# Gated attention: the place of an eviction, of the masks and of a weight split in the first four tiles

### What does this kernel compute?

```python
def gla_mixer(h, w_in, w_gate_f, bias_gate_f, w_gate_b, bias_gate_b, out_gain, w_out):
    proj = h @ w_in
    q, k, v, r, zf, zb = jnp.split(proj, cuts, axis=-1)        # 4 heads, key dim 128, value dim 256
    log_af = jax.nn.log_sigmoid(zf @ w_gate_f + bias_gate_f) / B_GATE_TAU
    log_ab = jax.nn.log_sigmoid(zb @ w_gate_b + bias_gate_b) / B_GATE_TAU
    o_f = gla_chunk(q, k, v, log_af, strict=False)
    o_b = flip(gla_chunk(flip(q), flip(k), flip(v), flip(log_ab), strict=True))
    o = rms_norm(o_f + o_b, out_gain) * jax.nn.silu(r)
    return o @ w_out

def gla_chunk(q, k, v, log_a, strict):                          # chunks of 64 tokens
    b = jnp.cumsum(log_a, axis=3)
    q_t, k_t, k_end = q * jnp.exp(b), k * jnp.exp(-b), k * jnp.exp(b_last - b)
    attn = jnp.where(mask, jnp.einsum("bhncd,bhnsd->bhncs", q_t, k_t), 0.0)
    ...
```

### Which lines change?

On ScalarE, in step 3, the eviction of tile 3 and the high split of the weights of tile 5 now come before `log_gate(1)`; before, they came after it. On VectorE, `masks_of_gla()`, which sets up the buffers for the masked copies, moves from step 3 into step 2, between the first gate's bias and its scan. And the low split of the weights of tile 5 (`lo_of` in step 3) now comes before `gate_sums(1)`, the second scan, instead of after it. No instruction is added or left out.

```diff
@@ ScalarE @@
                     log_gate(0)
                 elif i == 3:
                     exps(0)
-                    log_gate(1)
                 elif i == 4:
                     exps(1)
...
                     evac(scale=float(P) ** -0.5 if kind == "q" else 1.0)
                 if i < 24:
                     hi(2, D)
-                if 1 <= g < 4 and at in (0, 2):
+                if i == 3:
+                    log_gate(1)
+                elif 1 <= g < 4 and at in (0, 2):
                     log_gate(2 * g + at // 2)
@@ VectorE @@
                 if i == 2:
                     biased(0)
+                    masks_of_gla()
                     gate_sums(0)
                 elif i == 3:
-                    masks_of_gla()
                     biased(1)
-                    gate_sums(1)
...
                 if i < 24:
                     lo_of(3 if late else 2, D)
+                if i == 3:
+                    gate_sums(1)
```

### What does the profiler show before the change?

How to read it: one execution, slowest core, us unless ns; L and a number is a source line. 1 busy time by engine, 2 the same in 40 slices (tenths; PEclk the granted TensorE clock), 3 DMA queues, 4 the chain that set the end, 5 groups by cost and what they waited for, 6 DMA issues and landing times.

```text
span 3546.6 us, 45935 instructions
## 1 busy us (share of the span) xinstructions
PE 3509.2 (99%) x17180; PEld 2842.1 (80%) x17180; DVE 2071.5 (58%) x3438; ACT 1300.6 (37%) x2116; POOL 63.8 (2%) x122
## 2 busy tenths in 40 slices
PE   9999999999999999999999999999999999999999
PEld 7777777888876788888888777888888887778887
DVE  5777776666866567685334757433543347673334
ACT  5555554322343332233323444323332334443222
POOL 0000000000000000000000000000000000000000
PEclk9999999999999999999999999999999999999999
DMA  4222222656511265652333222323323332223232
GB/s 145 82 68 78 75 69 102 217 197 212 165 60 54 92 210 193 205 189 93 97 95 95 79 67 75 97 98 96 96 88 99 97 93 79 67 70 103 94 102 78
DMA packets 142102, 387.35 MB, mean 109 GB/s; under 512 B 21680, under 2 KB 63024, under 8 KB 141936
## 3 DMA queue, kind: packets, MB, share of 16 engines
q1 hardware_dynamic: 127024, 306.65, 27.0%
q0 software_dynamic: 14912, 78.52, 6.5%
HBM read 382.11 MB, written 2.10 MB: 108 GB/s over the span
## 4 chain that ended last, share of the span: by engine, by line
PE 93%; DVE 4%; issue 2%; ACT 1%; DMA 0%; SPq 0%; DVEq 0%; ACTq 0%
PE psP L1108 25%; PE psP L1113 25%; PE psP L1109 25%; PE psP L1258 3%; PE psP L1265 3%; PE psP L1259 3%; PE psS L1321 1%; PE psM L1627 1%; PE psS L1604 1%; PE psS L1487 1%; PE psS L1290 1%; PE psS L1303 0%; PE psS L1471 0%; PE psS L1309 0%; PE psS L1615 0%
## 5 line engine op out<-in xcount | busy, mean ns | idle before, releaser
L1108 PE MATMUL psP<-h_hi,w_hi 128*128 128x512 f32 x2664 | 1053.4, 395 | 5.3 <-ACT h_hi L717 2.2
L1109 PE MATMUL psP<-h_hi,w_lo 128*128 128x512 f32 x2664 | 1039.1, 390 | 0.0
L1113 PE MATMUL psP<-h_lo,w_hi 128*128 128x512 f32 x2664 | 1029.3, 391 | 0.0
L1720 DVE TENSOR_TENSOR w_lo<-raw,w_hi 128x1024 fp32r<-128x1024 f32 (+1 forms) x465 | 557.7, 1199 | 402.2 <-ACT w_hi L674 395.6
L680 ACT ACTIVATE ybuf<-psP 128x512 f32<-128x512 f32 (+1 forms) x401 | 239.4, 597 | 1205.3 <-PE psP L1113 1203.5
L1108 PEld LDWEIGHTS psP<-h_hi,w_hi 128*128 128x128 f32 x2664 | 501.0, 188 | 127.4 <-issue 26.1
L1113 PEld LDWEIGHTS psP<-h_lo,w_hi 128*128 128x128 f32 x2664 | 498.7, 188 | 108.6 <-DVE h_lo L1801 5.0
L1109 PEld LDWEIGHTS psP<-h_hi,w_lo 128*128 128x128 f32 x2664 | 501.3, 188 | 99.5
L674 ACT ACTIVATE w_hi<-raw 128x1024 fp32r<-128x1024 f32 (+1 forms) x465 | 480.7, 1034 | 97.2 <-PE psP L1113 97.2
L1108 PE MATMUL psP<-a_hi,w_hi 128*128 128x512 f32 x1248 | 486.5, 390 | 1.2 <-ACT a_hi L1061 1.2
L1109 PE MATMUL psP<-a_hi,w_lo 128*128 128x512 f32 x1248 | 485.9, 389 | 0.0
(11 more groups left out here) (333 smaller groups left out, 3534.4 us busy)
## 6 DMA issues: line engine op xcount, KB each, us to landing
raw<-in_gu SPq DMA_DIRECT2D x264, 512.0 KB, 3.3
adaw<-in_ada POOLq DMA_DIRECT2D x96, 768.0 KB, 5.8
raw<-in_down SPq DMA_DIRECT2D x96, 448.0 KB, 3.3
raw<-in_down SPq DMA_DIRECT2D x48, 512.0 KB, 3.6
raw<-in_qkv SPq DMA_DIRECT2D x40, 512.0 KB, 3.7
raw<-in_mix_in SPq DMA_DIRECT2D x34, 512.0 KB, 3.2
raw<-in_qkv SPq DMA_DIRECT2D x64, 256.0 KB, 3.0
raw<-in_wo SPq DMA_DIRECT2D x32, 512.0 KB, 3.3
```

What stands on the lines that cost most here:

```text
L1108: nc.tensor.matmul(psP[:, s, :], hi, rhs[0](kt), start=(n == 0), stop=False)
L1109: nc.tensor.matmul(psP[:, s, :], lo, rhs[0](kt), start=False, stop=False)
L1113: mm = nc.tensor.matmul(psP[:, s, :], w_hi[:, s, kt * P:kt * P + P], rhs[1](kt), start=False, stop=(n == K - 1))
L1720: v.tensor_tensor(w_lo[:, s, 0:cols], raw[:, s, 0:cols], w_hi[:, s, 0:cols].bitcast(F32), ALU.subtract)\
```

### How long did it take before?

| | |
|---|---|
| median of 3 runs | 3547.13 us |
| lowest, highest | 3547.12, 3547.46 us |
| profiled execution | 3548.39 us |
| its span | 3546.6 us |
| TensorE matmul busy (PE) | 3509.2 us, 99% |
| VectorE busy (DVE) | 2071.5 us, 58% |
| ScalarE busy (ACT) | 1300.6 us, 37% |
| mean granted TensorE clock | 0.996 |

### What was expected?

TensorE, busy for 99% of the span, was taken to bound the kernel. Wait 3.8 plus low clock 2.7 less 0.2 of remaining idle gave 6.3 us off, so 3540.8 us, range 3539.6 to 3543.6.

### Did it help?

Run time stayed within half a per cent, down by 0.17%.

| | before | after |
|---|---|---|
| median | 3546.4 us (20 runs) | 3540.43 us (20 runs) |
| lowest, highest | 3544.83, 3547.82 us | 3538.12, 3541.8 us |
| profiled execution | 3548.39 us | 3540.36 us |
| its span | 3546.6 us | 3538.6 us |

The ratio is 0.9983, 95% interval 0.9977 to 0.999: 6.0 us less, 0.17%.

The account below looks back on a forecast made before the run.

Parts of the forecast that it names:

- The wait: First value tile's transposes, inside tile 4: TensorE's idle 3.79 us shrinks to 0.1 or 0.2 us.
- The low clock behind the wait: The 5.60 us behind the wait at granted clock 0.51: about 2.7 us of lost matmul time come back.
- The masks fit into a hole on VectorE: The masks (1.3 us) go into a 2.10 us VectorE hole; second bias comes earlier, no work added.
- Just in time at the second value tile: In the second value tile, eviction until about 1000.2, transposes wanted about 1000.3; up to 0.3 us of new wait.
- The sum: Whole kernel: 3.8 + 2.7 - 0.2 = 6.3 us off, 0.18% of the time; no other stage changes.
- The strongest way to a slower kernel: Second gate's chain 4 us late, wait and low clock return in tile 5: 13 us against 6, about 3554; slower 0.04.

Follow-up runs that it names:

- ScalarE's half alone: Kernel before with only tile 3's eviction and the high weight split moved ahead of the second gate's functions, VectorE's order old; 3539.58 us beside 3546.07, ratio 0.9982.
- 13 matmuls: Kernel before with 13 unread 128x320 matmuls put in front of the first value tile's transposes, eviction still late; 3547.19 us beside 3546.07, ratio 1.0001.

### Why was the prediction right?

The main cause of the 6.0 us (3546.4 to 3540.43, ratio 0.9983, interval 0.9977 to 0.999) is the order of two pieces of work on ScalarE. Before, three functions of the second gate, which had to wait for biased logits, stood ahead of the eviction of tile 3, the first value tile. TensorE idled for 3.79 us at that tile's transposes, which stand inside tile 4, and its clock was low behind the wait. With the eviction alone moved ahead of those functions, and VectorE's order left as it was, the kernel took 3539.58 us beside 3546.07, ratio 0.9982 (0.9973 to 0.9991), and the stretch from the last matmul of tile 3 to the last of tile 4 took the 6.14 us of the changed kernel instead of 12.43.

- **The wait, predicted to shrink from 3.8 us to 0.1 or 0.2.** Right: in the changed kernel's trace the transposes come 0.17 us later than matmuls otherwise follow each other. The eviction started 0.43 us after the last matmul; 0.4 had been forecast.
- **The low clock behind the wait, predicted to cost 2.7 us and to go.** Right in kind, and nearly in size. In the 5.60 us behind the wait the granted clock was 0.51, the level of 1.2 GHz, after an idle TensorE; in the changed kernel it is 1.00 throughout. With the eviction as late as before but the idle time filled by 7 matmuls whose result nobody reads, the clock stayed at 1.00 and the stretch took 9.90 us: 2.53 us are the clock's, 3.76 the wait's. The kernel then took 3543.7 us beside 3546.62 (ratio 0.9992, 0.9983 to 1.0001), which fits but does not show it by itself. The forecast's 2.7 is 5.60 x 0.49, and 2.53 was measured. The Trainium skill, "TensorE: Matmul & The Clock Gate", section Terms, prices time at the lower level at its length times one minus the granted share; by these numbers this case agrees.
- **The masks fit into a hole on VectorE.** Right: the hole ahead of the first scan shrank from 2.10 to 0.85 us, and the first scan did not move (it starts 2.53 us ahead of tile 3's last matmul before, 2.50 after). What it buys is small. With ScalarE's half alone the second value tile's transposes came 0.28 us late, with the masks moved too they came on time; the medians do not show this 0.3 us. With the masks and the low split moved and the eviction left late, the wait fell by 1.37 us to 2.42, and the kernel took 3543.75 us beside 3546.07 (ratio 0.9992, 0.9983 to 1.0001).
- **Just in time at the second value tile, with up to 0.3 us of a new wait.** Right: its eviction ended 7.65 us after tile 3's last matmul (at 998.23; the forecast's 1000.2 was 7.6), and the transposes started at 998.56 without a wait.
- **The sum, 6.3 us.** The trace gives 12.43 - 6.14 = 6.29 us for the stage, and the medians 6.0. That the sum fits to 0.01 us is luck: it had 3.6 us for the wait (3.8 - 0.2) where 3.76 was measured, and 2.7 for the clock where it was 2.53, and the two misses cancel. So is part of the fit of the time: 3540.8 us was counted from 3547.13, the median of three runs; from 3546.4, the median of twenty, the same sum gives 3540.1, and 3540.43 was measured. The two profiled spans differ by 8.0 us, of which 2.02 arose before the first changed instruction, mostly from low-clock stretches of different length in the first 40 us.
- **The strongest way to a slower kernel**, the second gate's chain some 4 us later than reckoned, did not come: the second scan ended 5.87 us after tile 3's last matmul, against 5.8 in the forecast.

One piece of the reading was wrong without touching the sum. The text ahead of the forecast has the weights split in step 3 as those of tile 5. They are tile 6's, because the eviction moves the ring's position before the split is addressed. The forecast put no price on the low split. The expectation of the run that moved only the eviction and high split on ScalarE did, and missed: with the low split behind the second scan a wait of 0.8 to 1.3 us was expected at tile 5, and none came, since the split ended at 998.06 when tile 5 had been running since 996.91. With the whole change and the low split alone put back behind the scan, the kernel took 3540.04 us, ratio 0.9983 (0.9974 to 0.9992), beside 3546.07, and the stretch was 6.14 us as with the whole change. Moving the low split is worth nothing that these runs show.

### What carries over to other kernels?

On an engine that runs its program in order, put what another engine is about to need ahead of what must itself wait: here the eviction's input was ready, and it stood 3.8 us behind functions whose input was not. Price a wait of TensorE with the clock behind it, by reading the windows after the wait; here this added two thirds of the wait (2.5 on 3.8 us). Before a price is put on moving a buffer's producer, follow the ring position through the program to see which tile it feeds; an index wrong by one gave a wait that did not exist.

### What did the runs show of the hardware that was not expected?

The length of a low-clock stretch differs between runs at the same place, in front of which the program is the same. At the program's start TensorE waits 3.45 us in the trace before and 3.36 us in the one after. The matmuls behind it, 128x512, then start every 0.43 us instead of every 0.23, until 16.07 in the one (from 10.81) and only until 13.74 in the other (from 10.68): 5.3 against 3.1 us, some 13 matmuls against 8. (The profile's granted clock reads 0.52 there in the second and 1.00 in the first, so in the first the low level is read off this pace.) The Trainium skill, "TensorE: Matmul & The Clock Gate", Part 1, calls the count of slow matmuls run-variable, and these traces agree.

Later there are sixteen matmuls of one column each, with no wait in the rows (25.9 to 28.6 us before, 25.3 to 28.0 after). Behind them the clock falls, for about 7.0 us in one trace and 3.2 in the other. In the traces with 7 matmuls in the wait and with the low split put back it does not fall there at all; the first of these:

```profile
28.00:37.00 9.00, 9.00 (x51) 7.56 (x52) 6.75 (x9) 7.88 (x9) 0.00 (x0) 1.00 0.37 113
```

No run shows what makes it fall there. In all, tile 3's last matmul comes between 989.85 and 992.60 us in the seven traces, though the edits change nothing that holds TensorE up ahead of it. A saving of a few us is therefore better read from its stage than from two spans.

A float32 matmul of 128x320 left two records of 0.27 to 0.28 us each (26 records in 7.0 us for 13 matmuls, 14 in 3.95 for 7), where the 128x512 matmuls of the split operands follow each other every 0.23 us. A filling sized by counting matmuls was twice too long.
